# Attention in pairs of heads: values stationary in two column tiles, low key passes on 64 rows

## The diff under test

The query heads are laid out so that neighbours h and h + 1 belong to different kv heads. The probabilities of two heads are turned, and then their value products follow block by block: the values are stationary (64 columns, one kv head in either half of the output's partitions), the turned probabilities are streamed (128 columns). The result stands turned, is copied out by ScalarE and turned back by TensorE (`turn_back`) in the stage after. The low keys are kept on 64 rows for each kv head, and the low pass of a score uses these rows alone (high queries against low keys; low against low is left out); in most tiles two heads are scored together, high passes first, then the low ones. The low keys' space makes room for 16 instead of 8 turned blocks. Four heads instead of three are held ahead for tiles of up to 512 keys. VectorE has an order of its own, and the second half of the cached keys is turned earlier.

```diff
-    return 3 if keys_of(t) <= BW + P else 2
+    return 2 if keys_of(t) > BW + P else 3 if keys_of(t) > BW else 4
+def scored_together(t):
+    return 1 if t == SAMPLE or held_heads(t) == 3 else 2
...
 def attention_order(t):
-    scores = lambda h: [("score", h, c) for c in range(len(chunks_of(t)))]
-    groups = range(len(groups_of(t)))
-    held = held_heads(t)
-    order, last, exps = [step for h in range(held) for step in scores(h)] + [("exp", 0, 0)], None, 1
-    if t == SAMPLE:
-        order.append(("between", "ck", 1))
+    chunks, groups, heads = range(len(chunks_of(t))), range(len(groups_of(t))), heads_of(t)
+    together = scored_together(t)
+    ahead = held_heads(t)
+    scores = lambda h: [("score", h + i, c) for c in chunks for i in range(together)]
+    order, exps = [step for h in range(0, ahead, together) for step in scores(h)] + [("exp", 0, 0)], 1
+    values = []
     if t + 2 < TILES:
         order += [("exp", 1, 0), ("between", "iq", t + 2)]
         exps = 2
-    heads = heads_of(t)
     for h in range(heads):
         for g in groups:
             order.append(("turn", h, g))
-            if last:
-                order.append(("value", *last))
-            last = (h, g)
+            if h % 2 and len(groups) > 2 and g:
+                order.append(("value", h // 2, g - 1))
         if exps < min(heads, h + 2):
             order.append(("exp", exps, 0))
             exps += 1
-        if h + held < heads:
-            order += scores(h + held)
+        if h % together == 0 and h + ahead < heads:
+            order += scores(h + ahead)
         if t + 2 < TILES and h in BETWEEN_HEADS:
             if BETWEEN_HEADS[h] == "kv":
                 order.append(("exp", exps, 0))
@@ -146,7 +149,34 @@
             order.append(("between", *CACHED[t, h]))
         if (t, h) in RETAINED:
             order += [("between", *item) for item in RETAINED[t, h]]
-    return order + [("value", *last)]
+        if h % 2 and len(groups) > 2:
+            order.append(("value", h // 2, len(groups) - 1))
+        elif h % 2 and len(groups) > 1:
+            order += [("value", h // 2, g) for g in groups]
+        elif h % 2:
+            values.append(("value", h // 2, 0))
+        elif values:
+            order.append(values.pop())
+    return order + values
...
+def reduce_order(t):
+    order, later = [], {}
+    held, end = held_heads(t), len(groups_of(t)) - 1
+    for step in attention_order(t):
+        if step[0] != "score":
+            order.append(step)
+        elif step[1] < held or ("turn", step[1] - held, end) in order:
+            order.append(step)
+        else:
+            later.setdefault(step[1] - held, []).append(step)
+        if step[0] == "turn" and step[2] == end:
+            order += later.pop(step[1], [])
+    firsts = [i for i, step in enumerate(order) if step[0] == "score"]
+    for i, step in zip(firsts, sorted((order[i] for i in firsts), key=lambda step: step[1:])):
+        order[i] = step
+    return order
...
+TURNED = 16
...
-        kT_hi, kT_lo = (sb(f"kT_{x}", [P, KVH, NK], F32R) for x in ("hi", "lo"))
+        kT_hi = sb("kT_hi", [P, KVH, NK], F32R)
+        kT_lo = sb("kT_lo", [P, NK], F32R)
+        pT_first = sb("pT_first", [P, TURNED // 2, P])
+        place[0] += (NK - TURNED // 2 * P) * 4
...
-        pT = [sb(f"pT{i}", [P, 4, P]) for i in range(2)]
+        pT = [pT_first, sb("pT_second", [P, TURNED // 2, P])]
+        oT = pT[1][:, TURNED // 2 - 4:, :].rearrange("p j n -> p (j n)")
...
+            if t == SAMPLE:
+                take(("back", t), R_BANK["out"])
...
+            if t:
+                take(("back", t - 1), among=NB - 3 if t == SAMPLE else NB - 1)
...
+            size = max(len(group) for group in groups_of(t))
+            turned = [step[1:] for step in attention_order(t) if step[0] == "turn"]
+            half = TURNED // 2 // size
+            for i, (h, g) in enumerate(turned):
+                before = i - 2 * half
+                slot_of[t, h, g] = pT[i // half % 2], i % half * size
+                frees[t, h, g] = (t, turned[before][0] // 2, turned[before][1]) if before >= 0 else None
+            values = [step[1:] for step in attention_order(t) if step[0] == "value"]
+            for step in values[:-1]:
+                v += 1
+                value_no[(t, *step)] = v
+        def turned_probs(t, h, g, j, rows=P, n=1):
+            buf, first = slot_of[t, h, g]
+            return buf[0:rows, first + j:first + j + n, :]
+        def wait_slot(eng, t, h, g):
+            if frees[t, h, g]:
+                eng.wait_ge(value_done, value_no[frees[t, h, g]])
+            elif t:
+                wait_filled(eng, ("back", t - 1))
...
+                if t >= 2:
+                    turn_back(t - 2)
...
+            def turn_back(t):
+                wait_drained(pe, ("attended", t))
+                turn_rows(("back", t), oT, heads_of(t) // 2)
...
             def attend(t):
                 wait_drained(pe, ("turn_aq", "A", t))
                 if t == SAMPLE:
                     wait_drained(pe, ("turn_ck", 0, 1))
+                    wait_drained(pe, ("turn_ck", 1, 1))
                 for kind, h, n in attention_order(t):
                     if kind == "between":
                         between(h, n)
                     if kind in ("between", "exp"):
                         continue
-                    kv = h // (heads_of(t) // KVH)
                     key = (kind, h, n, t)
                     if kind == "score":
+                        if h % scored_together(t):
+                            continue
                         a, b = chunks_of(t)[n]
-                        if t == SAMPLE and kv == 1:
-                            wait_drained(pe, ("turn_ck", 1, 1))
-                        wait_free(pe, key)
-                        out = of(key)[:, 0:b - a]
-                        pe.matmul(out, aqT[:, h, :], kT_hi[:, kv, a:b], start=True, stop=False)
-                        pe.matmul(out, aqT[:, h, :], kT_lo[:, kv, a:b], start=False, stop=True).then_inc(*fills(key))
+                        both = [(h + i, ("score", h + i, n, t)) for i in range(scored_together(t))]
+                        for p, key in both:
+                            wait_free(pe, key)
+                            pe.matmul(of(key)[:, 0:b - a], aqT[:, p, :], kT_hi[:, p % KVH, a:b], start=True, stop=False)
+                        for p, key in both:
+                            r = half_rows(p % KVH)
+                            pe.matmul(of(key)[:, 0:b - a], aqT[r, p, :], kT_lo[r, a:b], start=False, stop=True)\
+                              .then_inc(*fills(key))
                     elif kind == "turn":
...
-                        wait_drained(pe, ("turn", h, n, t))
+                        for kv in range(KVH):
+                            wait_drained(pe, ("turn", 2 * h + kv, n, t))
                         if h == 0 and n == 0:
                             wait_free(pe, ("attended", t))
                             if t == SAMPLE:
                                 pe.wait_ge(vcache_in, 16)
                         for j, (blk, rows) in enumerate(groups_of(t)[n]):
                             last = blk == len([1 for g in groups_of(t) for _ in g]) - 1
-                            mm = pe.matmul(of(("attended", t))[:, h * HD:(h + 1) * HD],
-                                           pT[group_no[t, h, n] % 2][0:rows, j, :],
-                                           v_sb[0:rows, blk, kv * HD:(kv + 1) * HD],
-                                           start=(blk == 0), stop=last)
-                        if last:
-                            if h == heads_of(t) - 1:
-                                mm.then_inc(*fills(("attended", t)))
-                            else:
-                                mm.then_inc(value_done, 1)
+                            for kv in range(KVH):
+                                mm = pe.matmul(of(("attended", t))[half_rows(kv), h * P:(h + 1) * P],
+                                               v_sb[0:rows, blk, kv * HD:(kv + 1) * HD],
+                                               turned_probs(t, 2 * h + kv, n, j, rows)[:, 0],
+                                               start=(blk == 0), stop=last)
+                        if last and 2 * h + KVH == heads_of(t):
+                            mm.then_inc(*fills(("attended", t)))
...
-                    copy_x(t, aq_row[:].rearrange("p h d -> p (h d)"), of(key)[:]).then_inc(*drains(key))
+                    copy_x(t, aq_row[:].rearrange("p (j g) d -> p g j d", g=KVH),
+                           of(key)[:].rearrange("p (g j d) -> p g j d", g=KVH, d=HD)).then_inc(*drains(key))
...
-                        n = group_no[t, h, g]
                         wait_filled(act, key)
-                        wait_value(act, n - 2)
+                        wait_slot(act, t, h, g)
...
+            def copy_attended(t):
+                key = ("attended", t)
```

(72 more changed lines are left out.)

## What the kernel has to compute

```python
index = jnp.einsum('bqhl,bqh->bql', relu(einsum('bqhd,bld->bqhl', qi, ki)), wi)
index = jnp.where(admissible[None], index, -jnp.inf)
top_val, sel = lax.top_k(index, topk)                    # topk = 256 keys of each query
kg, vg = gather(k, sel), gather(v, sel)
qg = q.reshape(b, nq, ATT_KV_HEADS, ATT_HEADS // ATT_KV_HEADS, hd)
s = jnp.einsum('bqkgd,bqnkd->bqkgn', qg, kg) * (hd ** -0.5)
p = jax.nn.softmax(jnp.where(valid[:, :, None, None, :], s, -jnp.inf), axis=-1)
o = jnp.einsum('bqkgn,bqnkd->bqkgd', p, vg)
```

## Baseline

| | before |
|---|---|
| median of 3 runs | 829.03 us |
| the profiled execution, span | 829.7 us |
| TensorE busy (weight loads, overlapped) | 766.2 us, 92% (641.8 us) |
| VectorE / ScalarE / GpSimd busy | 484.5 / 337.0 / 168.0 us |
| chain that ended last: TensorE / VectorE / DMA / ScalarE / issue | 56 / 22 / 6 / 6 / 6% |

### One profiled run, no edit

The page is one execution under the profiler, slowest core; times in us unless marked ns, Lnnn a source line. Parts: engine busy times, 40 slices in busy tenths (PEclk is TensorE's granted clock), DMA queues, the critical chain, the costliest instruction groups (busy, mean ns, idle before and its releaser), DMA issues.

```text
span 829.7 us, 12299 instructions
## 1 busy us (share of the span) xinstructions
PE 766.2 (92%) x4167; PEld 641.8 (77%) x4167; DVE 484.5 (58%) x1188; ACT 337.0 (41%) x759; POOL 168.0 (20%) x361
## 2 busy tenths in 40 slices
PE   6899989899999898997999999999999999999993
PEld 5688868787878788877788887888788688888882
DVE  6543687979797897889756332323465533332244
ACT  6555565757575665667462111111245210101110
POOL 1332314131302113020203211222240111100111
PEclk9998999999999999999999999999999999999997
DMA  9620030303022010031446112222576632333431
GB/s 295 210 85 23 25 116 16 115 10 103 19 77 79 9 65 29 26 83 46 136 163 156 64 66 70 70 70 70 162 230 194 181 95 90 106 101 126 126 102 38
DMA packets 36863, 79.80 MB, mean 96 GB/s; under 512 B 13712, under 2 KB 14880, under 8 KB 35536
## 3 DMA queue, kind: packets, MB, share of 16 engines
q1 hardware_dynamic: 29968, 59.81, 23.1%
q0 software_dynamic: 6416, 19.31, 7.4%
q10 hardware_dynamic: 432, 0.09, 0.1%
HBM read 58.67 MB, written 20.53 MB: 95 GB/s over the span
## 4 chain that ended last, share of the span: by engine, by line
PE 56%; DVE 22%; DMA 6%; ACT 6%; issue 6%; POOL 2%; DVEq 0%; SPq 0%; ACTq 0%; POOLq 0%
PE bank L909 40%; DVE probs L1781 3%; PE bank L928 3%; DVE work L1632 3%; DMA xT<-turned_x 3%; DVE w_lo L1526 2%; PE bank L1086 2%; PE bank L941 2%; PE bank L1075 2%; DMA turned_x<-xT 1%; DMA stage<-in_w_out 1%; PE bank L1011 1%; DVE idx L1613 1%; DVE work L1667 1%; DVE top L1665 1%
## 5 line engine op out<-in xcount | busy, mean ns | idle before, releaser
L909 PE MATMUL bank<-w_hi,xT 128*128 128x512 f32 (+1 forms) x1040 | 335.9, 392 | 6.8 <-DVE xT L1559 4.0
L909 PEld LDWEIGHTS bank<-w_hi,xT 128*128 128x128 f32 x1040 | 194.6, 190 | 50.7 <-DMA xT<-turned_x 4.8
L909 PE MATMUL bank<-w_lo,xT 128*128 128x512 f32 (+1 forms) x520 | 200.5, 386 | 0.0
L909 PEld LDWEIGHTS bank<-w_lo,xT 128*128 128x128 f32 x520 | 99.0, 190 | 17.2
L1086 PE MATMUL bank<-v_sb,pT 128*128 128x64 f32 x648 | 87.9, 272 | 6.5 <-ACT pT L1334 6.3
L1086 PEld LDWEIGHTS bank<-v_sb,pT 128*128 128x128 f32 x648 | 81.8, 193 | 11.3 <-ACT pT L1334 10.6
L909 PE MATMUL bank<-w_hi,mT 128*128 128x512 f32 x256 | 82.9, 397 | 1.6 <-DVE w_lo L1526 1.6
L1334 ACT COPY pT<-bank 128x384 f32<-128x384 f32 (+3 forms) x108 | 50.7, 476 | 74.2 <-PE bank L1075 72.7
L1075 PE MATMUL bank<-ident,probs 128*128 128x128 f32 (+1 forms) x284 | 47.6, 280 | 17.9 <-ACT probs L1323 17.6
L909 PEld LDWEIGHTS bank<-w_hi,mT 128*128 128x128 f32 x256 | 48.1, 188 | 14.4 <-DVE w_lo L1526 3.2
L1323 ACT ACTIVATE probs<-probs,low 128x128 f32<-128x128 f32 (+7 forms) x60 | 47.9, 799 | 27.0 <-DVE low L1781 27.0
(11 more groups left out here) (231 smaller groups left out, 1246.1 us busy)
## 6 DMA issues: line engine op xcount, KB each, us to landing
xT<-turned_x SPq DMA_DIRECT2D x34, 512.0 KB, 4.0
stage<-in_w_in SPq DMA_DIRECT2D x40, 256.0 KB, 2.8
turned_x<-xT SPq DMA_DIRECT2D x9, 1024.0 KB, 5.2
xin<-in_x_prompt SPq DMA_DIRECT2D x16, 256.0 KB, 3.9
y_row<-in_x_prompt SPq DMA_DIRECT2D x16, 256.0 KB, 5.3
stage<-in_w_out SPq DMA_DIRECT2D x16, 256.0 KB, 3.0
out<-y_row POOLq DMA_DIRECT2D x16, 256.0 KB, 2.4
early<-in_w_in SPq DMA_DIRECT2D x3, 1024.0 KB, 6.8
```

The source lines that it names most:

```text
L909: mm = pe.matmul(out, (lo if which == 2 else hi)[:, k, :], (w_lo if which == 1 else w_hi)[slot][:, k, 0:width], start=(i == 0), stop=(i == ...
```

## Measured

Slower: a run takes 1.8% more time than it did.

The changed kernel takes 844.67 us (median of 4 runs, 841.9 to 845.67) where the kernel before takes 828.53 us beside it: ratio 1.0177, 95% interval 1.0148 to 1.0207.

A forecast was written before the change was run, and what follows sets the result against it. TensorE was taken to bound the attention stage, VectorE following closely. TensorE saves 40 + 7 - 4 - 10 = 33 us, of which nearly half, 15 us, comes through: 814 us, range 800 to 832.

The forecast's parts named there:

- turning the result back: 34 added transposes of the attention result on TensorE, taken to cost 4 us.
- The value products: Attention's value products on TensorE: two heads in two array halves at once, a pair costing one head's time, up to 40 us saved.
- The price of a change of split: Wait for the pipeline between whole and split arrays on TensorE, some 240 times, up to 0.15 us each, taken as 10 us.
- its rival: Every change of split drains the array in full, 36 us against 43 saved, pairs add waits: about 835 us; slower given 0.17.
- 7 us of gain: Low passes of the scores: pairs on different rows can overlap on TensorE, saving about 7 us.
- How much comes through: Share of TensorE's 33 us saving that shortens the launch: nearly half, 15 us, as VectorE's work and the exponentials' chain stay.

## Afterwards

### Why the prediction was wrong

The forecast was 814 us with a range of 800 to 832, and the kernel took 844.67 us: the direction was wrong.

**The main cause: TensorE has only a little less work, and it waits more and runs at the lower clock more.** The value products in two halves of the array take 27 us less of TensorE. The score passes with the split by rows take 12 us more, and turning the result back was put at 4 us, so some 11 us of work are saved (an estimate). Against that, from the turning of tile 1's queries to that of tile 8's, TensorE's waits grew from 28 to 42 us and its time at 1.2 GHz from 7 to 27 us. With the low passes put back on 128 rows and nothing else, the changed kernel took 837.64 us, so the split by rows is 7 to 8 of the 16 us (837.64 is 7.5 us above the 830.12 us of the kernel before beside it). Put alone into the kernel before, it took 844.96 us against 830.12, 15 us slower. With 128-row passes and heads scored one at a time, so that little but the column tiles is left, the kernel still took 835.75 us against 830.12, and there the column tiles ought to have been a gain.

**The value products: the overlap right, the size too large.** The prediction had the two halves of the array at work at the same time, so that a pair costs what one instruction did, with up to 40 us to save. Pairs of instructions start within 0.04 us of each other and move on by 0.11 us, as a single one did before. But the 40 us were half of the busy time of 87.9 us, in which the end of each group's last instruction is counted; from start to start, waits taken out, the products took 72 us and now take 45. The saving is 27 us, the changes of split within it.

**The price of a change of split, the step that failed first.** The prediction took a bit over a quarter of 0.15 us, 10 us for 240 changes, and left the full drain of 0.15 us to its rival. In a row of single passes each change between 128 and 64 rows cost 0.19 us, more than even the rival took; a pair of low passes behind two high ones cost 0.10 us going in and 0.20 coming out. The score passes took 47 us before and 59 us after, the overlap of the pairs included: a loss of 12 us where the prediction booked 7 us of gain, less about 6 for these changes (136 of its 240). When the low passes alone were put back on 128 rows, the score passes took 50 us and the launch 7 us less. TensorE's waits stayed as they were (42 and 41 us), and its time at the lower clock grew from 27 to 38 us. From the turning of the sample's queries to the end both kernels take 435 us, although 12 of the single passes lie there: in that part the price doesn't show.

**How much comes through, the step that failed by most.** "Nearly half of the saving" was a guess between two limits that had both been read: VectorE busy 42 us of 50, and TensorE's waits for exponentials. The runs showed that of the value products' saving nothing comes through. With low passes on 128 rows and heads scored singly, TensorE was busy 15 us less between 75 and 397 us than before, and its waits for exponentials grew from 15.2 to 30.2 us; the granted clock went from 0.99 to 0.96. The prediction had no term for the clock. The value products had been work that TensorE did while VectorE reduced the next scores between two steps of its search and ScalarE took the exponential. With them shortened and held back until both heads of a pair are turned, TensorE was idle in that place.

That the chain of VectorE and ScalarE takes the gain was shown by shortening it on both sides. With VectorE's search reduced to 64 columns, the kernel before took 818.19 us and the one with column tiles 814.56. With reduction and exponential on 64 columns too, 807.02 and 797.02. What the kernel with column tiles has more than its partner, over the attention stages:

| the chain | time of the launch | TensorE's waits | TensorE at 1.2 GHz |
|---|---|---|---|
| whole | +6 us | +15 us | +20 us |
| light search | -4 us | +18 us | +3 us |
| light search, reduction and exponential | -10 us | +8 us | 0 us |

The first step gave back the clock and left the waits; the second took away waits. If time at the lower clock costs half of itself (an estimate; seven transposes took 1.75 us there and 0.98 otherwise), waits and clock make 25, 20 and 8 us. The column tiles save 23 us after the turn back, so 29, 19 and 13 us are missing: most of it is accounted for, and some 4 to 5 us of the first and the last row are not.

**The stage that attends tile 7.** It is 3.8 us longer than before, and 2.7 us longer with 128-row passes and single scores. The second half of the cached keys is now turned there, but TensorE waits little for it:

```profile
395.74 1.56 PE L993 MATMUL bank<-ident,xin 128*128 128x128 f32 x8
399.42 1.07 PE L1138 MATMUL bank<-ident,probs 128*128 128x128 f32 x8 [0.21 <-DVE low L1858]
402.35 1.09 PE L1138 MATMUL bank<-ident,probs 128*128 128x128 f32 x8 [1.86 <-ACT probs L1388]
403.90 1.97 PE L993 MATMUL bank<-ident,xin 128*128 128x128 f32 x8 [0.46 <-DMA xin<-in_cache_k]
```

What differs more is the clock, 0.91 instead of 1.00 in the changed kernel, and with 128-row passes and single scores the waits for exponentials, 10.1 us instead of 6.2, at a clock of 0.94. With the light search the stage is again 2.5 us longer than its partner's, but with the short chain it is 1.5 us shorter. So the keys' place is not shown to cost anything; it was not tried by itself.

**What stays open.** The share of the clock is read from the traces and was not set by a run of its own. After 2.5 us of idle time, in the stage that attends tile 6, the granted clock was 0.57 over the next 5.7 us, and two high passes of 448 columns lasted 1.11 us together, where such a pair lasted 0.67 us earlier in that stage. The late place of the value products (after both heads) wasn't separated from their shortness, and neither were VectorE's own order and the four heads held ahead.

### What to carry to other kernels

Count the changes of split before the overlap: a half-array pass between whole-array passes costs more than it saves unless many of them stand together, as the 28 value instructions of a pair of heads did and the one or two low passes didn't. Take what a group of overlapping matmuls costs from start to start, and not from its busy time. And before work is taken from the busiest engine, ask what that work covers: here the value products stood over a chain through VectorE and ScalarE, and without them the engine waited there and then ran at the lower clock. A busy share of 92% with 15 us of waits for one releaser says that this chain may be next, and a kernel with that chain cut short tells cheaply what the saving is worth.

### What the runs showed of the hardware

- In a row of passes that alternate between 128 and 64 rows each change costs 0.19 us: 320 columns go from 0.15 to 0.34 us a pass, 512 columns from 0.23 to 0.42 us. A pair of 64-row passes between other passes costs 0.10 us going in and 0.20 coming out. Without a change the weights of the next pass were loaded under the pass ahead; across one the load of 0.19 us started with its own pass.
- Two column tiles of 64 stationary columns, float32, each streaming 128 columns, start within 0.04 us of each other and move on by 0.11 us a pair, where one instruction with 128 stationary and 64 streamed columns moved on by 0.11 us too. Going into that split made the first step 0.16 us, coming out made the last 0.21 us.
- Two low passes of 512 columns on different rows moved TensorE on by 0.43 us, the change of split behind them included, which is what one alone takes between whole-array passes (0.42 us). The Trainium skill, TensorE: Matmul & The Clock Gate, section "Why this matters for your kernels", states that products on distinct groups of rows run concurrently; the trace agrees, with starts less than 0.01 us apart, and it is the changes around them that cost.
- The mean granted clock of the execution fell from 0.985 to 0.972 with TensorE's idle times in the attention stages, although its busy time stayed the same (766 us).
